# First pair of heads searched head by head, and four expert slots' sums put between the queries

**Trace summary.** The page is one execution under the profiler, slowest core; times in us unless marked ns, Lnnn a source line. Parts: engine busy times, 40 slices in busy tenths (PEclk is TensorE's granted clock), DMA queues, the critical chain, the costliest instruction groups (busy, mean ns, idle before and its releaser), DMA issues. The chain is left out here.

```text
span 2395.9 us, 25072 instructions
## 1 busy us (share of the span) xinstructions
PE 1985.2 (83%) x8710; PEld 950.9 (40%) x8710; DVE 1294.6 (54%) x3280; ACT 752.8 (31%) x2211; POOL 647.8 (27%) x650
## 2 busy tenths in 40 slices
PE   7799778888888898766999999888887888887765
PEld 5577645322223332222444554465322223332221
DVE  4486846477667766654100211036477667766754
ACT  3200012444344434433111221022344344444443
POOL 0000003444444354431010000103443444444441
PEclk9898788999999999977999999998999999999987
DMA  9999748999999999996699769927999999999995
GB/s 312 374 335 351 270 149 311 409 426 427 427 427 427 426 407 427 427 427 285 271 390 367 276 238 385 350 113 281 393 427 427 427 427 426 426 427 427 427 427 232
DMA packets 123902, 874.96 MB, mean 365 GB/s; under 512 B 19742, under 2 KB 29726, under 8 KB 38775
## 3 DMA queue, kind: packets, MB, share of 16 engines
q0 software_dynamic: 92160, 662.74, 66.6%
q1 hardware_dynamic: 30751, 198.03, 22.1%
q10 hardware_dynamic: 864, 12.58, 1.4%
HBM read 861.99 MB, written 118.81 MB: 409 GB/s over the span
## 5 line engine op out<-in xcount | busy, mean ns | idle before, releaser
L1489 PE MATMUL tail_acc<-tail_ring,tail_diag 128*128 128x512 f32 x1248 | 614.5, 619 | 136.1 <-ACT tail_diag L1346 135.2
L1631 POOL DMA_INDIRECT tail_ring<-in_peer_uv,tail_idx x348 | 361.9, 1040 | 891.8 <-PE tail_acc L1489 475.3
L1234 DVE CUSTOM_DVE_ANT_0 tail_ring<-tail_ring,all_h 128x1024 f32<-128x1024 f32 x348 | 424.0, 1223 | 236.0 <-DMA tail_ring<-in_peer_uv,tail_idx 234.2
L1489 PE MATMUL tail_acc<-mid_wring,tail_diag 128*128 128x512 f32 x800 | 392.6, 620 | 77.7 <-ACT tail_diag L1346 77.1
L1489 PEld LDWEIGHTS tail_acc<-tail_ring,tail_diag 128*128 128x128 f32 x1248 | 219.2, 191 | 517.1 <-ACT tail_diag L1346 332.2
L1234 DVE CUSTOM_DVE_ANT_0 mid_wring<-mid_wring,all_h 128x1024 f32<-128x1024 f32 x228 | 278.3, 1223 | 181.3 <-DMA mid_wring<-in_peer_uv,tail_idx 181.1
L1340 ACT ACTIVATE tail_gelus<-tail_dots 128x1 f32<-128x1 f32 x576 | 116.2, 202 | 725.4 <-DVE tail_dots L1234 725.2
L1631 POOL DMA_INDIRECT mid_wring<-in_peer_uv,tail_idx x228 | 247.9, 1087 | 319.6 <-PE tail_acc L1489 271.0
L1745 PE MATMUL mix_acc<-mid_wring,all_hT 128*128 128x512 f32 x576 | 278.9, 620 | 1.5 <-PEq L80 1.4
L1489 PEld LDWEIGHTS tail_acc<-mid_wring,tail_diag 128*128 128x128 f32 x800 | 141.9, 192 | 316.2 <-ACT tail_diag L1346 199.4
L1346 ACT ACTIVATE tail_diag<-all_ident,tail_weights 128x128 f32<-128x128 f32 x512 | 205.5, 401 | 27.4 <-PE tail_acc L1489 11.0
(11 more groups left out here) (359 smaller groups left out, 2005.4 us busy)
## 6 DMA issues: line engine op xcount, KB each, us to landing
mid_wring<-in_w_qkv SPq DMA_DIRECT2D x18, 2048.0 KB, 8.7
mix_ring<-in_kT POOLq DMA_DIRECT2D x16, 1024.0 KB, 7.5
mix_ring<-in_v_rows POOLq DMA_DIRECT2D x16, 1024.0 KB, 12.7
out_kv_s<-in_cache_kv_w SPq DMA_DIRECT2D x8, 2016.0 KB, 68.6
mix_ring<-in_kT POOLq DMA_DIRECT2D x16, 768.0 KB, 10.4
mix_ring<-in_v_rows POOLq DMA_DIRECT2D x16, 768.0 KB, 11.0
mid_wring<-in_w_ab ACTq DMA_DIRECT2D x4, 2048.0 KB, 27.4
tail_w_big<-in_w_query SPq DMA_DIRECT2D x8, 1024.0 KB, 12.0
```

Of the source, the lines that this page charges most:

```text
L1234: V.tensor_tensor_reduce(out=u, in0=u, in1=h[:, g, :], scale=1.0, scalar=0.0, op0=ALU.mult, op1=ALU.add, accum_out=dots[:, n:n + 1]).then_ ...
L1489: last = mm(acc[g][:, c * 512:(c + 1) * 512], diag[:, n % DIAGS, :], v[:, c * 512:(c + 1) * 512], start=first, stop=final)
L1631: pool.indirect_dma_start(slot(r), None, table, bass.IndirectOffsetOnAxis(ap=idx[:, j, i:i + 1], axis=0)).then_inc(landed[r], 16)
```

**Old kernel.**

| | before |
|---|---|
| median of 3 runs | 2399.56 us (2396.57 to 2403.55) |
| span of the profiled execution | 2395.9 us |
| PE busy | 1985.2 us (83%) |
| DVE busy | 1294.6 us (54%) |
| ACT busy | 752.8 us (31%) |
| POOL busy | 647.8 us (27%) |
| HBM read and written | 409 GB/s over the span |
| L1489 sums, L1234 dots, L1631 gathers | 2048, 576 and 576 instructions |

**Reference program.**

```
def _peer(x, w_q, sub_keys, u_tab, v_tab):
    q = (xt @ w_q).reshape(n, PEER_HEADS, 2, PEER_HALF)
    s = jnp.einsum('nhck,hcmk->nhcm', q, sub_keys)
    ts, ti = lax.top_k(s, PEER_TOPK)
    cand_s = ts[:, :, 0, :, None] + ts[:, :, 1, None, :]
    cand_i = ti[:, :, 0, :, None] * N_KEYS + ti[:, :, 1, None, :]
    best_s, best_p = lax.top_k(cand_s, PEER_TOPK)
    idx = jnp.take_along_axis(cand_i, best_p, axis=-1)
    gate = jax.nn.softmax(best_s, axis=-1)
    ...
    ue = u_tab[ic]
    ve = v_tab[ic]
    a = jax.nn.gelu(jnp.einsum('nd,nhkd->nhk', xc, ue).astype(jnp.float32), approximate=False) * gc
    return jnp.einsum('nhk,nhkd->nd', a.astype(ve.dtype), ve)
```

**Patch.** In both tails:
- **Head by head.** `search(0)` and `scores(0)` are gone. `scores_head(i)` makes one head's two products, for head 0 into the two banks of `acc[1]`, for head 1 into `scores_p`, and comes right behind that head's query. `search_head(i)` is the search for one head, with its own indices, exponential (`exps_head`) and gates, and runs for head 0, then head 1. At its end DVE waits for that head's exponential. PE waits before output product (1,0), which writes `acc[1]`, until head 0's scores are read there.
- **Gathers.** Slots 0 to 15 need only head 0's indices, slots 16 to 31 head 1's.
- **Slots 0 to 3** (`FIRST_SLOTS`) are put between the queries on PE and ScalarE, and on DVE their dots have no steps of search 1 ahead of them. Search 1 begins ahead of slot 4's dot. Queries 6 to 9 come behind slots 5, 7, 9 and 11, and their copies behind slots 6, 8, 10 and 12.

```diff
+FIRST_SLOTS = 4
...
+        first_score = lambda i, c: (ps if i else acc[1])[:, c * 512:c * 512 + NKEY]
...
+                def search_head(i):
+
+                    s = lambda m: first_score(i, m % 2)
+                    mine = slice(i * TOPK, (i + 1) * TOPK)
+                    pair = (2 * i, 2 * i + 1)
+                    dve.wait_ge(score_ready, i + 1)
+                    for m in pair:
+                        ch.step(V.max(ts[:, m, 0:8], s(m)))
+                    for m in pair:
+                        ch.settle(lag=1)
+                        ch.step(V.match_replace(sc[:, m, :], ts[:, m, 0:8], s(m), NEG))
+                    for m in pair:
+                        ch.settle(lag=1)
+                        ch.step(V.max(ts[:, m, 8:16], sc[:, m, :]))
+                    for m in pair:
+                        ch.step(V.max_index(ti[:, m, 0:8], ts[:, m, 0:8], s(m)))
+                    mark["scores_read", 0 if i else "first"] = ch.n
...
+                    ch.step(V.tensor_tensor(be[:, 0, i, :], bs[:, i, :], over(bs[:, i, 0], 1, TOPK), ALU.subtract))
+                    mark["exp", 0, i] = ch.n
...
+                    for half in range(2):
+                        ch.step(V.tensor_tensor(hot[:, half, mine, :], over(partf[:, half, mine], 2, TOPK),
+                                                over(iota[:], 1, TOPK), ALU.is_equal))
+                    for half in range(2):
+                        ch.settle(lag=1)
+                        ch.step(V.tensor_tensor(hot[:, half, mine, :], hot[:, half, mine, :],
+                                                over(tif[:, 2 * i + half, :], 1, TOPK), ALU.mult))
...
+                    mark["idx", 0, i] = ch.n
+                    dve.wait_ge(exp_ready, i + 1)
+                    ch(V.reciprocal(total[:, 0, i:i + 1], total[:, 0, i:i + 1]))
+                    ch.step(V.tensor_scalar(gate[:, 0, mine], be[:, 0, i, :], total[:, 0, i:i + 1], None, ALU.mult))
+                    mark["gate", 0, i] = ch.n
...
-                for _ in search(0):
-                    pass
-                exp_after[0] = -1
+                search_head(0)
+                search_head(1)
...
-                        for _ in range(3):
+                        for _ in range(3 if n >= FIRST_SLOTS else 0):
...
+                def exps_head(i):
+                    act.wait_ge(dve_steps, mark["exp", 0, i])
+                    A(be[:, 0, i, :], be[:, 0, i, :], ACT.Exp, accum_out=total[:, 0, i:i + 1]).then_inc(exp_ready, 1)
...
                 copy_columns("ffn", 2)
-                exps(0)
+                exps_head(0)
+                exps_head(1)
                 root("ffn", 1)
                 copy_columns("ffn", 1)
-                for i in range(2, 6):
-                    copy_query(i)
+                copy_query(2)
+                copy_query(3)
+                weigh(0)
+                weigh(1)
+                copy_query(4)
+                weigh(2)
+                weigh(3)
+                copy_query(5)
                 done = {0: finish(0), 1: finish(1)}
-                for n in range(N_SLOTS):
+                for n in range(FIRST_SLOTS, N_SLOTS):
                     for j in range(1, len(PAIRS)):
                         if exp_after[j] == n:
                             exps(j)
                     weigh(n)
-                    if n in (2, 4, 6, 8):
-                        copy_query(5 + n // 2)
+                    if n in (6, 8, 10, 12):
+                        copy_query(3 + n // 2)
...
+                def scores_head(i):
+                    if i == 0:
+                        pe.wait_ge(const_in, 16 * 2)
+                    else:
+                        pe.wait_ge(mean_ready, 2)
+                    pe.wait_ge(q_copied, i + 1)
+                    for c in range(2):
+                        r = slice(c * 64, c * 64 + 64)
+                        last = mm(first_score(i, c), qT[r, i, 0:128], keysT[r, i, :], start=True, stop=True)
+                    last.then_inc(score_ready, 1)
...
                 query(0)
+                scores_head(0)
                 query(1)
-                scores(0)
+                scores_head(1)
+                pe.wait_ge(dve_steps, mark["scores_read", "first"])
                 project_out(1, 0)
                 turn("ffn", 2)
                 project_out(1, 1)
                 turn("ffn", 1)
-                for i in range(2, 6):
-                    query(i)
+                query(2)
+                query(3)
+                weighted_sum(0)
+                weighted_sum(1)
+                query(4)
+                weighted_sum(2)
+                weighted_sum(3)
+                query(5)
                 scores(1)
                 done = {0: finish(0), 1: finish(1)}
-                for n in range(N_SLOTS):
+                for n in range(FIRST_SLOTS, N_SLOTS):
                     j, i = divmod(n, PAIR)
                     if i == PAIR // 2 and j + 2 < len(PAIRS):
                         scores(j + 2)
                     weighted_sum(n)
-                    if n in (1, 3, 5, 7):
-                        query(6 + n // 2)
+                    if n in (5, 7, 9, 11):
+                        query(4 + n // 2)
...
-                    if i == 0:
+                    if j == 0 and i % TOPK == 0:
+                        pool.wait_ge(dve_steps, mark["idx", 0, i // TOPK])
+                    elif i == 0:
                         pool.wait_ge(dve_steps, mark["idx", j])
```

More of the change, by code:

```diff
@@ L1142, in search @@
                     s = lambda m: ps[:, score_at(m)]
-                    dve.wait_ge(score_ready, j + 1)
+                    dve.wait_ge(score_ready, j + 2)
                     for m in range(4):
@@ L1190, in search @@
                     if j >= 2:
-                        dve.wait_ge(exp_ready, j - 1)
+                        dve.wait_ge(exp_ready, j)
                     ch.step(V.tensor_tensor(be[:, j % 2], bs[:], over(bs[:, :, 0], 2, TOPK), ALU.subtract))
@@ L1221, in search @@
                     yield from rest(3)
-                    dve.wait_ge(exp_ready, j + 1)
+                    dve.wait_ge(exp_ready, j + 2)
                     ch(V.reciprocal(total[:, j % 2], total[:, j % 2]))
@@ L1226, in search @@
                     mark["gate", j] = ch.n
+                def search_head(i):
[14 more added lines that the diff above has]
+                    mark["scores_read", 0 if i else "first"] = ch.n
+                    for m in pair:
+                        ch.settle(lag=3)
+                        ch.step(V.max_index(ti[:, m, 8:16], ts[:, m, 8:16], sc[:, m, :]))
+                    ch.step(V.tensor_tensor(cand[:, i, :].rearrange("q (a b) -> q a b", a=TOPK),
+                                            over(ts[:, 2 * i, :], 2, TOPK), over(ts[:, 2 * i + 1, :], 1, TOPK), ALU.add))
+                    ch.settle(lag=1)
+                    ch.step(V.tensor_copy(tif[:, 2 * i:2 * i + 2, :], ti[:, 2 * i:2 * i + 2, :]))
+                    ch.settle(lag=1)
+                    ch(V.max(bs[:, i, 0:8], cand[:, i, :]))
+                    ch(V.match_replace(cand2[:, i, :], bs[:, i, 0:8], cand[:, i, :], NEG))
+                    ch.step(V.max(bs[:, i, 8:16], cand2[:, i, :]))
+                    ch.step(V.max_index(bp[:, i, 0:8], bs[:, i, 0:8], cand[:, i, :]))
+                    ch.settle(lag=1)
+                    ch.step(V.max_index(bp[:, i, 8:16], bs[:, i, 8:16], cand2[:, i, :]))
+                    ch.step(V.tensor_tensor(be[:, 0, i, :], bs[:, i, :], over(bs[:, i, 0], 1, TOPK), ALU.subtract))
+                    mark["exp", 0, i] = ch.n
+                    ch.settle(lag=1)
+                    ch.step(V.tensor_scalar(part[:, 0, mine], bp[:, i, :], 4, None, ALU.logical_shift_right))
+                    ch.step(V.tensor_scalar(part[:, 1, mine], bp[:, i, :], 15, None, ALU.bitwise_and))
+                    ch.settle()
+                    ch(V.tensor_copy(partf[:, :, mine], part[:, :, mine]))
+                    for half in range(2):
+                        ch.step(V.tensor_tensor(hot[:, half, mine, :], over(partf[:, half, mine], 2, TOPK),
+                                                over(iota[:], 1, TOPK), ALU.is_equal))
+                    for half in range(2):
+                        ch.settle(lag=1)
+                        ch.step(V.tensor_tensor(hot[:, half, mine, :], hot[:, half, mine, :],
+                                                over(tif[:, 2 * i + half, :], 1, TOPK), ALU.mult))
+                    for half in range(2):
+                        ch.settle(lag=1)
+                        ch.step(V.tensor_reduce(rowf[:, half, mine], hot[:, half, mine, :], AX_X, ALU.add))
+                    ch.settle()
+                    ch.step(V.scalar_tensor_tensor(out=idx[:, 0, mine], in0=rowf[:, 0, mine], scalar=float(NKEY),
+                                                   in1=rowf[:, 1, mine], op0=ALU.mult, op1=ALU.add))
+                    mark["idx", 0, i] = ch.n
```

(7 more changed lines are left out.)

**Effect.** Change in run time: +0.43%.

| | before | after |
|---|---|---|
| median | 2396.23 us (10 runs, 2392.61 to 2403.55) | 2407.57 us (10 runs, 2401.02 to 2417.46) |
| ratio | | 1.0043 (95%: 1.0031 to 1.0055) |
| span of the profiled execution | 2395.9 us | 2402.6 us |
| DVE instructions | 3280 | 3308 |
| POOL busy | 647.8 us | 644.2 us |

By the ratio the kernel became slower by 0.43%, that is 10.3 us (7.4 to 13.2); the two medians lie 11.3 us apart. The forecast was slower, by 16.

A forecast was written before the change was run, and what follows sets the result against it. PE getting through its ten queries, counted in 2.45 us slots, was taken to bound each tail. Terms 1 to 5 sum to 17.7 us, less 9.8 for four slots: +7.9 a tail, +16 in all, about 2415.5 us; range 2403 to 2423.

The forecast's parts named there:

- What bounds a tail's head: PE getting through its ten queries, counted in slots of 2.45 us, sets a tail's length, not the first gather's start.
- Search by head: On DVE, each head's search takes 7.8 us; the first gather leaves 8.3 us earlier.
- Term 1: DVE stalls for head 0's exponential at the end of its search, delaying group 1's residual sums: +4.2 us a tail.
- Term 2: PE idles ahead of slot 0's sum for query 3's copy, the Gelu table and the weighing: 2.85 us a tail.
- Term 4: PE idles 1.6 us a tail behind query 4, for its copy and the weighing of slot 2.
- Term 5: PE's sums of slots 2 and 3 among the queries: +3.43 us a tail.
- Term 3: PE's sums of slots 0 and 1 among the queries, partly at lowered clock: +5.65 us a tail, bounds 3.4 and 7.6.
- The same price as before: The 3.7 us gap and slow pair move from slots 0 and 1 to 4 and 5: no new term, none saved.
- second rival: PE keeps its clock at 1.00 ahead of slots 0 and 4: +3.5 us a tail, 2406.6 us; chance 0.17.
- The first: The first gather sets each tail's end, so 8.3 us earlier gathers give 2383 us; chance 0.11.
- The third: Table switches at stall and Gelu cost twice 1.28 us, or ScalarE runs late under full DMA: 2421 us; chance 0.12.
- The fourth: A head's search takes far more than 8 us, so the first gather starts no earlier: 2423 us; chance 0.02.

The follow-up runs named there:

- e1: The search by head alone, with slots and queries in the order of the kernel before; 1.0043, +10.3 us against before.
- e2: e1 with both heads' reciprocals and gates moved behind head 1's search; 1.0014, +3.4 us against before.
- e7: e6 with slots 4 and 5 ahead of the scores, query 6 right behind them, search 1 begun ahead of slot 8's dot; 0.9944, -13.4 us against before.
- e8: The order of e7 with the search of before for the pair of heads; 0.9942, -13.9 us against before.
- e5: The changed kernel with two extra copies of 128 columns on ScalarE ahead of weighing slot 0; 1.0064, +15.3 us against before.
- e4: The changed kernel's order of slots among queries, with the search of before for the pair of heads; 1.0040, +9.6 us against before.
- e3: The changed kernel with both heads' reciprocals and gates moved behind head 1's search; 1.0016, +3.8 us against before.
- e9: The changed kernel with search 1 begun ahead of slot 8's dot instead of slot 4's; 1.0006, +1.4 us against before.
- e6: e3 with ScalarE weighing slots 0 and 1 ahead of copying query 3, slots 2 and 3 ahead of copying query 4; 0.9978, -5.3 us against before.

**Why the prediction was right, and where its size was off.**

- **What bounds a tail's head**: right, and shown. e1 and e2 move the first gather by 8 us for no gain, e7 and e8 are equal without it, and the table follows the last query.
- **Search by head**: forecast 7.8 us a head; head 0 took 7.9. First gather 8.3 us earlier; it was 8.2. Head 0's scores are taken up at 348.41 and its indices written at 356.27. The wait ahead of output product (1,0) cost nothing, as said.
- **Term 1, DVE's stall**: forecast 4.2 us, it was 4.4, and the turn of group 1 came 4.5 later. e1 against e2 prices it by itself: 10.3 - 3.4 = 7 us for two tails, where twice 4.2 was forecast; the intervals reach that.
- **Term 2, the gap ahead of slot 0**: forecast 2.85, it was 2.76. **Term 4**: forecast 1.6, it was 395.31 less the end of query 4 at 393.80, 1.5. **Term 5**: 3.43, it was 3.54.
- **Term 3, the pair of slots 0 and 1**: this is the term that was mis-sized. I took 5.65 us from a gap "nearly the same" as 3.0 us; the pair took 3.51 in both tails. That is 2 x 2.1 = 4.3 us of the 5 to 6 by which the forecast was too high. The lower bound of 3.4 was in the range, but I chose the row behind 3.0 us as nearest, and nearest wasn't near enough: e5 shows that half a microsecond decides.
- **"The same price as before" for slots 4 and 5**: the gap was (2.91 against 3.01), the pair wasn't. In tail 0 it took 3.70 instead of 6.15, 2.4 us less; in tail 1 6.08 instead of some 5.2, 0.9 more.
- **Queries 2 and 3**: forecast 6.0 us from tail 0 before. In the changed kernel their rows last 6.75 us in tail 0 and 6.98 in tail 1, and in e7 5.96 and 7.55, with the same idle time ahead in both tails. What sets this wasn't tried.
- **The sum**: forecast 17.7 us later per tail, less 9.8. The last query came 14.2 us later in tail 0 and 16.4 in tail 1.
- **The range**: 2407.57 lies inside 2403 to 2423, but below the 2409 to 2421 that the prediction gave its main account, and just above where it drew the line to no change, 2406.8. The direction and the path were foreseen. That the time came in range owes something to its lower end, which was drawn to take in part of the second rival.
- **Rivals.** The first (gathers set the end) is refuted by e1, e2, e7 and e8. The second (the clock holds) came true in three of its four places, which is why the result is near its edge. The third has no table switch behind it. The prediction's own row could have told: exp started at 361.46, 0.43 us behind the end of the table's load, so a drain of more than a microsecond behind the load had no room there, and it was wrong to say that the trace didn't rule it out. A late ScalarE, its other half, is what e4 met; but full DMA alone isn't its cause, since the changed kernel's copy came 0.04 us behind query 3 (383.65, 383.69) with DMA at 375 GB/s in 382 to 384, as in e4 (365 to 388 in 378 to 384). The fourth didn't occur.

Left open: what ScalarE waits for in the late copies of e4 and of before, what sets the time of queries 2 and 3, and why the pair behind 2.91 us ran at the full clock once, in tail 0 of the changed kernel, and in no other kernel. None was tried by itself.

**What to carry to other kernels.**

Where a ring of buffers is full before its consumer starts, as here, don't expect a gain from starting the loads earlier; find the engine whose work frees the buffers and count its idle time. Moving independent work into such a stretch helps only if the producers it needs (here ScalarE's table load and weighing, DVE's dots) are themselves moved ahead of the waits in their queues: the kernel with slots among the queries lost 4 us in e3 and, with those producers ahead and two more slots, gained 13 to 14 in e7 and e8. A long serial block that others are queued behind should not end in a wait for another engine; put behind the next independent block, the wait cost DVE nothing here, and two tails gained 7 us.

**What was not expected of the hardware.**

PE's clock turned on a fraction of a microsecond of idle time. Behind a gap of 2.76 us the pair of sums took 3.5 us in six of six cases (the changed kernel, e3 and e9, two tails each). Behind 2.91 or 2.92 it took 3.7 once and 5.2 to 6.6 nine times (after, e3, e4, e5, e6). Behind 3.0 us and more it took 5.0 to 6.5 each time (before, e1, e2, e4, e5). Beyond its own length a gap with a slow pair behind it cost 1.5 to 3.1 us. The gaps of 2.76 and of 2.91 lie at different places, behind queries and behind the scores, so only e5 varies the length of one gap by itself, from 2.76 to 3.30 us.
